# A decoder block on eight cores: its first loads split between SyncE's plain DMAs and GpSimd's converting DMAs

## The chip, the cores and the metric

The kernel runs on all 8 cores of one Trainium2 chip, one batch element on each core, with no communication between them. The metric is the device time in microseconds (us) of the slowest core; several executions are timed, and one more is recorded by the hardware profiler.

## The reference

Per batch element x is 2048 tokens by 1024 channels. One input projection gives queries, keys, values, gates and the inputs of a convolution branch. Cut to what matters here:

```python
proj = h @ w_in[l]                                   # (B,S,D_IN)
q, k, v, g_attn, glu, g_conv, gates = jnp.split(proj, SPLITS, axis=-1)
...
o = diff_attention(q, k, v, lam, rel_bias)            # 4 heads, two softmaxes each, causal
o = rms_norm(o, subln_w[l]) * (1.0 - lambda_init)
o = o.reshape(B, S, ATTN_WIDTH) * jax.nn.silu(g_attn)
y_attn = o @ w_attn_proj[l]
...
u = a * jax.nn.sigmoid(bgate)
u = causal_depthwise_conv(u, conv_w[l], conv_b[l])    # width 31
u = layer_norm(u, conv_ln_g[l], conv_ln_b[l])
u = jax.nn.silu(u) * jax.nn.silu(g_conv)
y_conv = u @ w_conv_proj[l] + b_conv_proj[l]
...
merged = jax.nn.sigmoid(gate_attn) * y_attn + jax.nn.sigmoid(gate_conv) * y_conv
out = merged @ w_out[l]
h = layer_norm(DEEPNORM_ALPHA * h + out, post_ln_g[l], post_ln_b[l])
```

All inputs are float32 in DRAM; the matmuls take bf16 operands.

## The kernel before

The kernel is written per engine. `ORDER` holds one string for each engine; each letter is the next piece of a list made in `pieces()`, and `tensor_program`, `scalar_program`, `vector_program`, `gpsimd_program` and `sync_program` emit their engine's instructions in that order. Pieces wait for each other through semaphores by name; `Queue.wait_ge` leaves out a wait that its engine has already made. An engine's own queue is strictly in order, waits included.

The work goes in three stages: the projections of v, q, k, the gates and the convolution's inputs (up to about 120 us); attention with the convolution branch between its steps; and the merge with the output projection and the final layer norm. Only the first is touched.

The transposed x is kept in SBUF as `xT`, bf16, 8 chunks of 128 channels by 2048 tokens; w_v as `wv`; the columns of w_in for q, k and attention gate of head 0 as `wh[0]`. For the first two blocks of 512 tokens (t = 0 and 1), x comes in four pieces of two chunks (k = 0 to 3), 512 KB of f32 each; w_v in four pieces of 512 KB, and w_head of head 0 in four pieces of 384 KB. A "quarter" below is piece k of all three for t = 0: 1408 KB of f32. GpSimd issues all of them (L1089, L1091, L1093) as DMAs that convert f32 to bf16 on the way, in this order:

```python
loads = [x for k in range(4) for x in (("x0", k), ("wv", k), ("wh0", k))] + [("x1", k) for k in range(4)]
loads += [("wab", 0), ("x", 2), ("x", 3), ("wab", 1), ("wh", 1), ("wgc",), ...
```

Of these, wgc (L1106) is the first that waits: for the last v unit, since it overwrites `wv`.

TensorE begins with seven accumulations side by side in seven PSUM banks: four v units (banks 4 to 7, wv against xT), and q, k and gate of head 0 (banks 1 to 3, xT against wh). `quarter(t, k, b)` (L523) runs the two matmuls of piece k into bank b. The string starts with 21 of them (k = 0 to 2), then "vvvvkqg" finishes each bank with k = 3: for t = 0 that is 14 matmuls for each k, 8 on wv and then 6 on wh. Piece k waits for its x piece and its weight piece (L526, L527). The same is then done for t = 1, mixed with other units (`unit`, L534: 8 matmuls each).

ScalarE and VectorE empty the PSUM banks: v units by turns (L725, L891), k on ScalarE (L731), q on VectorE (L897), the gate by a tanh on ScalarE (L716) and a product on VectorE (L825). Before the first v unit is done ScalarE has no work, and VectorE has only memsets (`setup`). SyncE's first DMAs are the small parameters (L1211 to L1216), and they wait for x2, the third block of x. ScalarE's table load is placed by the compiler at its first instruction.

`osb`, `rs`, `od`, `ssq`, `rstd`, `oab` are first written in attention; `sga` follows them in SBUF.

Of the kernel before, what the change touches and what calls it, by code (L numbers as in the profile page):

```python
# [10 lines left out]
F32 = mybir.dt.float32  # L11
# [14 lines left out]
NTB = 16  # L26
# [25 lines left out]
class Queue:  # L52
# [7 lines left out]
    def wait_ge(self, name, value):  # L60
# [13 lines left out]
NSGA = 4  # L74
NSL = 6
# [12 lines left out]
    "act": (  # L88
        "vvkgvkvbbvbglvkkbvbbbvbbbbbbbbbeeegeeeeeekeekeSeeeekeSoooeeSgeeeoooeeeeeeSkeeMeeeoooeeeeeeLeeReeoooeeyeegeyeyeyeekeeeegeeoooSeSekeekeoooeeeg"
        "SeSeekeeMeeeoooegeeeeeeLoeooeeReeyeygeyeeSyeeekeegeeeSooeoeSkeekeoooeeegeeekeeMeSeeoooegeeeeeeLoooeeReeyeegeyeyeeceeSyeeceeeeSgoooeeeeoocoSe"  # L90
        "eceeegeeeSceeoMeooeceegeeeLRoooyccycycccyccGGccGGGGGGGGGGGGGGGGGGGQGNGGQGQNGGNGGQGGGGGNQGGQGGGGNNGQGNGQGGGNGGGGGGGQGGGQNGGGGGNGQGGQGGGGNGNGQ"
        "NGQGGGGGGNGGGQZQZ"),
    "dve": (
        "0vvqgvvuvq1q2u3v46quv5guvuuuuuu7u8uuuuuygqyyyrlodsmrlgfoFTdsmCfqCFCMrqCloTdVsmfFqrlyTodgsAmAUqfUyFATUgyrAlodsmfFryoldgTsmfqFCMCrCClgTodVUsmq"
        "fFrlqodyTsAmUgAAqfUyFAUUTgyrlodsmfyrlodFgTCsmMqCfFCCgrlTodVsmqfFrlqoydTAgUAUsmAcfFycTUgArUolydsmcfrFlocdysmgfTcMCrFlcodCgCTsCmVfFAcrloUAccUd"
        "cTcsmcfAFUTAcUcccWwwwWWwWwWWwWwwwWRwWiWWRiwjhjhRwiWGWRjGDiwhwjWWWwWhwGwRGiDwDWjRiWjDhwRwhGGiWRjihWwwjWhWwwGWDwDWGWwRRiwjhWDwiDWwjWhwRWwWijhR"
        "WwWwijwWhwWRijhRiwWjHWwWhwWwHwWRnizzjRnizjzEE"),
    "pool": (
        "xxx1xxxxxxxxxxxxxxxxxxxxxYoQYpYoxQYpoQpSSSYoQSpYoQYpoQpYoQpoxSSQSpSYYoQpoQYYpoQpoSSSQSpccoQYpoxQpxYcYcYcoQxcpxSSScoxccQSpcxcxcxmmccmxcxxmxcx"
        "xmxmxxxmmmmrmrmmrmrmmmmrmrmrmmrmmmmrmrmmGmrGDmDmrmGmDmGrDmmrDmmmDrZZr"),  # L100
    "sp": (
        "12uuuuuuuuuuuuuuuunxxxxxssxxssxxssxxssxxssxxssxssssss"),
}
# [16 lines left out]
def pieces():  # L120
# [219 lines left out]
def build(T=SEQ, D=D_MODEL):  # L340
# [143 lines left out]
    def tensor_program(e):  # L484
# [7 lines left out]
        def wait_x(t, k=None):  # L492
            if t > 1:
                q.wait_ge("x%d" % t, 16)
            else:
                for i in range(4) if k is None else (k,):
                    q.wait_ge("x%d%d" % (t, i), 16)

        def wait_head(h):
            if h == 0:  # L500
                for k in range(4):
                    q.wait_ge("whp%d" % k, 16)
            else:
                q.wait_ge("wh_%d" % (h % 2), 16 * ((h + 1) // 2))
# [202 lines left out]
    def scalar_program(e):  # L707
# [106 lines left out]
    def vector_program(e):  # L814
# [476 lines left out]
```

## Time and profile before

| what | value |
|---|---|
| median of 3 runs | 632.45 us (631.72 to 657.91) |
| the profiled execution's own time | 631.76 us |
| its span, slowest core (core 4) | 630.0 us |
| spans of the eight cores | 627.3 to 630.0 us |
| TensorE busy | 593.0 us, 94% |
| mean granted TensorE clock of the cores | 0.992 to 0.997 |

Span is from the first to the last instruction of a core; the time of an execution holds 1.76 us more here. PE is TensorE's matmuls, PEld its weight loads, DVE is VectorE, ACT is ScalarE, POOL is GpSimd, SP is SyncE; a q behind a name is the engine's queue of DMA issues. PEclk is the granted TensorE clock as a share of 2.4 GHz. The GB/s of a view count the bytes that a DMA writes: a converting DMA reads twice as many. "To landing" is from the issue of a DMA until its data is complete.

### The profile page before, as it was taken

The numbers are of one execution on the slowest core, as the hardware profiler recorded it, in microseconds if no ns is written. First come the engines' busy times: TensorE is split into PE (matmuls) and PEld (weight loads), VectorE is DVE, ScalarE is ACT, GpSimd is POOL, SyncE is SP. The second block draws the span as 40 slices with busy tenths as digits, with TensorE's granted clock in tenths as the row PEclk, the third lists the DMA queues.
The fourth block names the chain that finished last, engine by engine and source line by source line (L and its number), as shares of the span: only waits on it lengthen the run. The fifth ranks groups of instructions, "written<-read, shape, count | busy, mean of one in ns | idle before, by whom it ended". The sixth has DMA issues, their size and how long they took to land.

```text
span 630.0 us, 12269 instructions; the slowest of 8 cores (627.3 to 630.0 us)
## 1 busy us (share of the span) xinstructions
PE 593.0 (94%) x4282; PEld 309.3 (49%) x4282; DVE 289.7 (46%) x524; ACT 302.0 (48%) x462; POOL 211.3 (34%) x214
## 2 busy tenths in 40 slices
PE   3799999999999999999999998799999999999993
PEld 1344444455555555555555553344444444477781
DVE  0113215213655457745655467732225346365476
ACT  0211111368797878777977664322123315324442
POOL 9000000003252315322433647364212322235964
PEclk9899999999999999999999999999999999999997
DMA  8997271011401111321011554629410033044432
GB/s 105 165 153 100 68 136 34 12 53 50 83 17 42 51 38 20 86 53 38 5 41 28 96 91 117 101 38 201 97 33 35 1 100 135 0 135 135 143 126 101
DMA packets 28320, 48.25 MB, mean 77 GB/s; under 512 B 6079, under 2 KB 19812, under 8 KB 27876
## 3 DMA queue, kind: packets, MB, share of 16 engines
q0 software_dynamic: 9152, 19.93, 20.7%
q1 hardware_dynamic: 19108, 27.54, 14.5%
q8 instruction: 36, 0.59, 0.4%
q14 instruction: 24, 0.20, 0.1%
HBM read 50.13 MB, written 8.39 MB: 93 GB/s over the span
## 4 chain that ended last, share of the span: by engine, by line
PE 82%; DMA 5%; DVE 4%; issue 3%; ACT 3%; POOL 2%; POOLq 0%; DVEq 0%; ACTq 0%
PE pd L508 49%; PE pd L621 9%; PE pd L672 9%; PE pd L601 5%; PE pd L563 4%; PE pd L531 3%; DMA wv<-w_v 3%; PE pd L591 2%; DMA wab<-w_ab 2%; DVE upad L948 1%; ACT th L716 1%; ACT pT L742 1%; ACT osb L750 1%; PE pd L629 1%; POOL upad L1155 0%
## 5 line engine op out<-in xcount | busy, mean ns | idle before, releaser
L742 ACT ACTIVATE pT<-pd 128x1024 bf16<-128x1024 f32 (+3 forms) x160 | 138.4, 900 | 37.5 <-PE pd L601 32.6
L508 PE MATMUL pd<-xT,wg 128*128 128x512 bf16 (+1 forms) x640 | 117.5, 336 | 1.9 <-DVE th L825 1.9
L508 PEld LDWEIGHTS pd<-xT,wg 128*128 128x128 bf16 x640 | 62.4, 98 | 51.4 <-issue 3.1
L789 ACT ACTIVATE sg<-pd 128x512 f32<-128x512 f32 (+1 forms) x80 | 39.1, 509 | 100.0 <-PE pd L508 76.4
L1180 POOL TENSOR_TENSOR mergedT<-sg,sg 128x512 bf16<-128x512 f32 (+1 forms) x40 | 46.8, 1173 | 104.5 <-DVE sg L1013 51.7
L621 PE MATMUL pd<-vaug,pT 128*128 128x130 bf16 x1088 | 80.2, 221 | 1.6 <-ACT osb L750 1.3
L508 PE MATMUL pd<-xT,wh 128*128 128x512 bf16 x336 | 79.5, 379 | 2.0 <-DVE oaT L1001 1.5
L621 PEld LDWEIGHTS pd<-vaug,pT 128*128 128x128 bf16 x1088 | 64.6, 98 | 27.8 <-issue 20.2
L716 ACT ACTIVATE th<-pd 128x512 f32<-128x512 f32 x48 | 28.4, 600 | 66.6 <-PE pd L508 53.9
L672 PE MATMUL pd<-wout,mergedT 128*128 128x512 bf16 x256 | 57.2, 379 | 0.0
L508 PE MATMUL pd<-xT,wab 128*128 128x512 bf16 x256 | 56.6, 379 | 0.5 <-DMA wab<-w_ab 0.5
L1160 POOL TENSOR_TENSOR osb<-osb,rs 128x512 f32<-128x512 f32 x16 | 18.9, 1182 | 95.9 <-DVE rs L962 95.9
L508 PEld LDWEIGHTS pd<-xT,wh 128*128 128x128 bf16 x336 | 30.5, 98 | 39.3 <-issue 8.4
L601 PE MATMUL pd<-qT,kT 64*128 64x512 bf16 (+3 forms) x320 | 48.1, 351 | 0.9 <-ACT pT L742 0.6
L1013 DVE SCALAR_TENSOR_TENSOR sg<-pd,bcp,sg 128x512 f32<-128x512 f32 (+1 forms) x40 | 25.4, 641 | 33.1 <-PE pd L508 28.7
L508 PEld LDWEIGHTS pd<-xT,wab 128*128 128x128 bf16 x256 | 24.8, 98 | 31.3 <-issue 1.5
L672 PEld LDWEIGHTS pd<-wout,mergedT 128*128 128x128 bf16 x256 | 24.9, 98 | 29.6 <-issue 0.9
L1011 DVE TENSOR_TENSOR sg<-pd,sg 128x512 f32<-128x512 f32 (+1 forms) x40 | 23.2, 579 | 33.6 <-PE pd L508 32.9
L1025 DVE SCALAR_TENSOR_TENSOR hres<-xres,pd 128x1024 f32<-128x1024 f32 x16 | 19.5, 1221 | 33.5 <-PE pd L672 29.4
L508 PE MATMUL pd<-oaT,wap 128*128 128x512 bf16 (+1 forms) x160 | 34.2, 336 | 0.0
L508 PE MATMUL pd<-upad,wcp 128*128 128x512 bf16 (+1 forms) x160 | 34.2, 336 | 0.0
L508 PE MATMUL pd<-xT,wv 128*128 128x512 bf16 x128 | 29.4, 379 | 3.7 <-DVE th L825 2.8
(121 smaller groups left out, 723.8 us busy)
## 6 DMA issues: line engine op xcount, KB each, us to landing
xres<-x SPq DMA_DIRECT2D x16, 512.0 KB, 6.0
y<-hres SPq DMA_DIRECT2D x14, 512.0 KB, 3.2
u<-upad SPq DMA_DIRECT2D x192, 33.8 KB, 1.9
wg<-w_gate POOLq DMA_DIRECT2D x8, 512.0 KB, 6.5
wh<-w_head POOLq DMA_DIRECT2D x3, 768.0 KB, 9.2
u<-upad SPq DMA_DIRECT2D x64, 33.7 KB, 1.9
xT<-xt POOLq DMA_DIRECT2D x8, 256.0 KB, 16.2
wab<-w_ab POOLq DMA_DIRECT2D x4, 512.0 KB, 17.9
```

What stands on the lines that cost most here:

```text
L508: ins = e.matmul(out, left(c), right(c), start=(c == 0), stop=(c == n - 1))
L563: ins = e.matmul(ps[FB][32 * gl:32 * gl + 32, :], w4[:, 4 * cc + gl, k, :], u4[sl][:, gl, 4 * k:4 * k + 512], start=(k == 0), stop=(k == N ...
L601: ins = e.matmul(ps[bank][:, 0:512 - c0], kT[hs][pr, j * 128:(j + 1) * 128], qT[hs][pr, t * 512 + c0:(t + 1) * 512], start=near(i) is None ...
L621: ins = e.matmul(ps[own][:, col:col + 130], pT[i % 4][:, c, (rr - r) * 128:(rr - r + 1) * 128], vaug[:, j, h, :], start=(j == 0 and first) ...
L672: ins = e.matmul(ps[bk[hf]][:, :], mergedT[ti % 2][:, c, r * 128:(r + 1) * 128], wout[:, c, hf * 512:(hf + 1) * 512], start=(c == 0), stop ...
L716: e.activation(out=th_of(*key), in_=bank, func=AF.Tanh, **more).then_inc(signals[kind], 1)
L742: e.activation(out=pT[i % 4][:, :, 0:ncol], in_=src[:, :, 0:ncol], func=AF.Exp, scale=SCALE).then_inc(signals["exp"], 1)
L789: e.activation(out=sg[p][plan.sg[ti, lo, m]][:, 0:w], in_=ps[plan.bank["mg", ti, lo, m][p]][:, 0:w], func=AF.Sigmoid).then_inc(signals["si ...
L1011: e.tensor_tensor(out=s, in0=bank, in1=s, op=ALU.mult).then_inc(signals["m1"], 1)
L1013: e.scalar_tensor_tensor(out=s, in0=bank, scalar=bcp[:, m:m + 1], in1=s, op0=ALU.add, op1=ALU.mult).then_inc(signals["m2"], 1)
L1025: e.scalar_tensor_tensor(out=hres[sl][:, :], in0=xres[k % NXR][:, :], scalar=ALPHA, in1=pdd[bk[0] // 2][:, :], op0=ALU.mult, op1=ALU.add, ...
L1180: e.tensor_tensor(out=mergedT[ti % 2][:, m, lo:lo + w], in0=sg[0][s][:, 0:w], in1=sg[1][s][:, 0:w], op=ALU.add).then_inc(signals["mt"], 1)
```

## The change

The first quarter (k = 0 of x for t = 0, of w_v and of w_head) goes another way. SyncE issues three plain DMAs at its start, f32 into three new buffers: `firstx` and `firstv` (128x2x512 f32) and `firsth` (128x2x384 f32), which lie where `osb` and its neighbours are written later. VectorE converts x into `xT` (`castx`, after its memsets), ScalarE converts w_v and then w_head into `wv` and `wh[0]` (`cast`, its two first instructions). TensorE's pieces with k = 0 wait for the conversions in place of the DMAs. GpSimd issues the rest as before, three DMAs fewer. TensorE's order stays as it is.

```diff
@@ ORDER @@
     "act": (
-        "vvkgvkvbbv...
+        "WWvvkgvkvbbv...
     "dve": (
-        "0vvqgvvuvq...
+        "0Xvvqgvvuvq...
     "pool": (
-        "xxx1xxxxxxxxxxxxxxxxxxxxxYoQ...
+        "xxx1xxxxxxxxxxxxxxxxxxYoQ...
     "sp": (
-        "12uuuuuuuuuuuuuuuunxx...
+        "fff12uuuuuuuuuuuuuuuunxx...
@@ pieces() @@
-    loads = [x for k in range(4) for x in (("x0", k), ("wv", k), ("wh0", k))] + [("x1", k) for k in range(4)]
+    loads = [x for k in range(1, 4) for x in (("x0", k), ("wv", k), ("wh0", k))] + [("x1", k) for k in range(4)]
@@ build() @@
+    A.p = epi_off
+    first = {"x": A.alloc("firstx", [128, 2, 512], F32), "wv": A.alloc("firstv", [128, 2, 512], F32), "wh": A.alloc("firsth", [128, 2, 384], F32)}
+    assert A.p <= sga_off
@@ tensor_program @@
                 for i in range(4) if k is None else (k,):
-                    q.wait_ge("x%d%d" % (t, i), 16)
+                    if (t, i) == (0, 0):
+                        q.wait_ge("castx", 1)
+                    else:
+                        q.wait_ge("x%d%d" % (t, i), 16)
+
+        def wait_wv(k):
+            if k == 0:
+                q.wait_ge("cast", no["cast", "wv"])
+            else:
+                q.wait_ge("wv%d" % k, 16)
+
+        def wait_wh0(k):
+            if k == 0:
+                q.wait_ge("cast", no["cast", "wh"])
+            else:
+                q.wait_ge("whp%d" % k, 16)
...
-            q.wait_ge("wv%d" % k if b > 3 else "whp%d" % k, 16)
+            (wait_wv if b > 3 else wait_wh0)(k)
@@ scalar_program @@
+            if kind == "cast":
+                what, = a
+                q.wait_ge("first_" + what, 16)
+                e.copy(out=(wv if what == "wv" else wh[0])[:, 0:2, :], in_=first[what][:, :, :]).then_inc(signals["cast"], 1)
@@ vector_program @@
+            if kind == "castx":
+                q.wait_ge("first_x", 16)
+                e.tensor_copy(xT[:, 0:2, cols(0)], first["x"][:, :, :]).then_inc(signals["castx"], 1)
@@ sync_program @@
+            if kind == "first":
+                what, = a
+                e.dma_start(out=first[what][:, :, :], in_={"x": xt0_d[0][0], "wv": wv_d[0], "wh": wh0_d[0]}[what]).then_inc(signals["first_" + what], 16)
```

TensorE at its very start, before (numbers behind a name are the buffer's; a wait names the semaphores: x00 and wv0 are the DMAs of x and w_v for k = 0, whp0 that of w_head):

```order
L531 MATMUL pd<-wv_65,xT_43 128x512 [waits x00,wv0]
L531 MATMUL pd<-wv_65,xT_43 128x512 x7
L531 MATMUL pd<-xT_43,wh_63 128x512 [waits whp0]
L531 MATMUL pd<-xT_43,wh_63 128x512 x5
L531 MATMUL pd<-wv_65,xT_43 128x512 [waits x01,wv1]
```

And TensorE at its start now:

```order
L551 MATMUL pd<-wv_65,xT_43 128x512 [waits castx,cast]
L551 MATMUL pd<-wv_65,xT_43 128x512 x7
L551 MATMUL pd<-xT_43,wh_63 128x512 [waits cast]
L551 MATMUL pd<-xT_43,wh_63 128x512 x5
L551 MATMUL pd<-wv_65,xT_43 128x512 [waits x01,wv1]
```

The matmuls and their order are the same; only what the first 14 wait for is another. ScalarE at its start, before:

```order
L725 CAST vaug_75<-pd 128x4x128 [waits unit] x2
L731 CAST kT_73<-pd 128x512 [waits unit]
L716 ACTIVATE th_86<-pd 128x512 [waits unit]
L725 CAST vaug_75<-pd 128x4x128 [waits unit]
L731 CAST kT_73<-pd 128x512 [waits unit]
```

And ScalarE at its start now:

```order
L745 CAST wv_65<-firstv_110 128x1024 [waits first_wv]
L745 CAST wh_63<-firsth_111 128x768 [waits first_wh]
L749 CAST vaug_75<-pd 128x4x128 [waits unit] x2
L755 CAST kT_73<-pd 128x512 [waits unit]
L736 ACTIVATE th_86<-pd 128x512 [waits unit]
```

Two conversions stand ahead of what was first. SyncE at its start now; before, its list began with the relb row:

```order
L1238 DMA firstx_109<-xt 128x1024
L1238 DMA firstv_110<-w_v 128x1024
L1238 DMA firsth_111<-w_head 128x768
L1241 DMA relb_116<-rel_bias 32x4 [waits x2]
L1242 DMA ohs_117<-onehot 33x384
```

Three DMAs have come in ahead of the wait for x2, and they wait for nothing.

## Rows read from the trace of the kernel before

**Rows 1.** The page's first line.

```profile
span 630.0 us, 12269 instructions; the slowest of 8 cores (627.3 to 630.0 us)
```

**Rows 2.** Timeline of TensorE, 9 to 45 us: start, busy, instruction, idle time before it.

```profile
9.48 3.57 PE L531 MATMUL pd<-wv,xT 128*128 128x512 bf16 x8 [9.48 <-DMA wv<-w_v]
...
15.41 1.91 PE L531 MATMUL pd<-wv,xT 128*128 128x512 bf16 x8
...
19.69 1.89 PE L531 MATMUL pd<-wv,xT 128*128 128x512 bf16 x8 [1.07 <-DMA wv<-w_v]
...
24.98 2.93 PE L531 MATMUL pd<-wv,xT 128*128 128x512 bf16 x8 [2.11 <-DMA wv<-w_v]
...
29.68 1.89 PE L531 MATMUL pd<-wv,xT 128*128 128x512 bf16 x8
```

**Rows 3.** By stretch: PE, PEld, DVE, ACT, POOL busy (x), granted clock, DMA share, GB/s.

```profile
24.00:27.00 3.00, 2.02 (x7) 0.87 (x8) 0.69 (x1) 0.71 (x1) 0.00 (x0) 0.78 1.15 163
29.70:77.50 47.80, 47.80 (x220) 21.35 (x219) 13.98 (x35) 8.17 (x15) 0.00 (x0) 1.00 0.73 113
```

**Rows 4.** By line: GpSimd's first DMA; w_v, w_head, k = 0; the same, k = 3.

```profile
L1089 POOL DMA_DIRECT2D xT<-xt x1: 915/915/915, 1.6 to 1.6; - x1
...
L1091 POOL DMA_DIRECT2D wv<-w_v x1: 557/557/557, 2.5 to 2.5; - x1
...
DMA to landing us min/median/max: 6.9/6.9/6.9
...
L1093 POOL DMA_DIRECT2D wh<-w_head x1: 536/536/536, 3.0 to 3.0; - x1
...
DMA to landing us min/median/max: 8.2/8.2/8.2
...
L1091 POOL DMA_DIRECT2D wv<-w_v x1: 546/546/546, 8.3 to 8.3; - x1
...
DMA to landing us min/median/max: 16.5/16.5/16.5
...
L1093 POOL DMA_DIRECT2D wh<-w_head x1: 536/536/536, 8.9 to 8.9; - x1
...
DMA to landing us min/median/max: 17.0/17.0/17.0
```

**Rows 5.** DMA queues, 590 to 625 us; line L1249, SyncE's plain loads of 512 KB.

```profile
q1 hardware_dynamic: 1296, 4.46, 35.3%
...
L1249 SPq DMA_DIRECT2D xres<-x x16: 327/386/736, 425.3 to 604.1; - x16
...
DMA to landing us min/median/max: 3.4/6.0/15.4
```

**Rows 6.** DMA queues (packets, MB, share of 16 engines) and an issue, 42 to 56 us.

```profile
q0 software_dynamic: 926, 1.84, 91.2%
q1 hardware_dynamic: 458, 0.26, 15.0%
...
lamt<-lambda_qk SPq DMA_DIRECT2D x1, 128.0 KB, 14.5
```

**Rows 7.** Timelines of VectorE and ScalarE at their starts; a group of the page.

```profile
1.17 0.17 DVE L829 MEMSET identf<- 128x128 f32 x1 [1.17 <-PEq L346]
...
25.68 0.69 DVE L891 CAST vaug<-pd 128x512 bf16<-128x512 f32 x1 [23.41 <-PE pd L531]
...
26.29 1.28 ACT L725 ACT_TABLE_LOAD   x1 [26.29 <-PE pd L531]
...
L742 ACT ACTIVATE pT<-pd 128x1024 bf16<-128x1024 f32 (+3 forms) x160 | 138.4, 900 | 37.5 <-PE pd L601 32.6
```

**Rows 8.** Timeline, 41 to 92 us: SyncE's first DMA, two starts of TensorE.

```profile
41.52 0.39 SPq L1211 DMA_DIRECT2D relb<-rel_bias  x1
...
46.52 1.89 PE L508 MATMUL pd<-wv,xT 128*128 128x512 bf16 x8
...
91.84 27.79 PE L508 MATMUL pd<-xT,wab 128*128 128x512 bf16 x128 [0.54 <-DMA wab<-w_ab]
```

More of the change, by code:

```diff
@@ L88 @@
     "act": (
[L89 to L92, printed above, removed]
+        "WWvvkgvkvbbvbglvkkbvbbbvbbbbbbbbbeeegeeeeeekeekeSeeeekeSoooeeSgeeeoooeeeeeeSkeeMeeeoooeeeeeeLeeReeoooeeyeegeyeyeyeekeeeegeeoooSeSekeekeoooee"
@@ L93 @@
+        "egSeSeekeeMeeeoooegeeeeeeLoeooeeReeyeygeyeeSyeeekeegeeeSooeoeSkeekeoooeeegeeekeeMeSeeoooegeeeeeeLoooeeReeyeegeyeyeeceeSyeeceeeeSgoooeeeeooco"
+        "SeeceeegeeeSceeoMeooeceegeeeLRoooyccycycccyccGGccGGGGGGGGGGGGGGGGGGGQGNGGQGQNGGNGGQGGGGGNQGGQGGGGNNGQGNGQGGGNGGGGGGGQGGGQNGGGGGNGQGGQGGGGNGN"
+        "GQNGQGGGGGGNGGGQZQZ"),
     "dve": (
-        "0vvqgvvuvq1q2u3v46quv5guvuuuuuu7u8uuuuuygqyyyrlodsmrlgfoFTdsmCfqCFCMrqCloTdVsmfFqrlyTodgsAmAUqfUyFATUgyrAlodsmfFryoldgTsmfqFCMCrCClgTodVUsmq"
@@ L95 @@
[L95 to L97 removed]
+        "0Xvvqgvvuvq1q2u3v46quv5guvuuuuuu7u8uuuuuygqyyyrlodsmrlgfoFTdsmCfqCFCMrqCloTdVsmfFqrlyTodgsAmAUqfUyFATUgyrAlodsmfFryoldgTsmfqFCMCrCClgTodVUsm"
@@ L98 @@
+        "qfFrlqodyTsAmUgAAqfUyFAUUTgyrlodsmfyrlodFgTCsmMqCfFCCgrlTodVsmqfFrlqoydTAgUAUsmAcfFycTUgArUolydsmcfrFlocdysmgfTcMCrFlcodCgCTsCmVfFAcrloUAccU"
+        "dcTcsmcfAFUTAcUcccWwwwWWwWwWWwWwwwWRwWiWWRiwjhjhRwiWGWRjGDiwhwjWWWwWhwGwRGiDwDWjRiWjDhwRwhGGiWRjihWwwjWhWwwGWDwDWGWwRRiwjhWDwiDWwjWhwRWwWijh"
+        "RWwWwijwWhwWRijhRiwWjHWwWhwWwHwWRnizzjRnizjzEE"),
     "pool": (
-        "xxx1xxxxxxxxxxxxxxxxxxxxxYoQYpYoxQYpoQpSSSYoQSpYoQYpoQpYoQpoxSSQSpSYYoQpoQYYpoQpoSSSQSpccoQYpoxQpxYcYcYcoQxcpxSSScoxccQSpcxcxcxmmccmxcxxmxcx"
@@ L100 @@
-        "xmxmxxxmmmmrmrmmrmrmmmmrmrmrmmrmmmmrmrmmGmrGDmDmrmGmDmGrDmmrDmmmDrZZr"),
+        "xxx1xxxxxxxxxxxxxxxxxxYoQYpYoxQYpoQpSSSYoQSpYoQYpoQpYoQpoxSSQSpSYYoQpoQYYpoQpoSSSQSpccoQYpoxQpxYcYcYcoQxcpxSSScoxccQSpcxcxcxmmccmxcxxmxcxxmx"
+        "mxxxmmmmrmrmmrmrmmmmrmrmrmmrmmmmrmrmmGmrGDmDmrmGmDmGrDmmrDmmmDrZZr"),
     "sp": (
-        "12uuuuuuuuuuuuuuuunxxxxxssxxssxxssxxssxxssxxssxssssss"),
+        "fff12uuuuuuuuuuuuuuuunxxxxxssxxssxxssxxssxxssxxssxssssss"),
 }
@@ L140, in pieces @@
           "o": each("out", range(NTB))}
-    act = {"v": each("v_act", V_ACT), "k": each("k", k), "g": each("t_ga", each("ga", ga)), "b": each("t_b", each("b", mt)),
+    act = {"W": each("cast", ("wv", "wh")), "v": each("v_act", V_ACT), "k": each("k", k), "g": each("t_ga", each("ga", ga)), "b": each("t_b", each("b", mt)),
            "c": each("t_gc", each("gc", gates["act"])), "y": each("t_y", each("y", tc)), "l": [("lam",)], "e": each("exp", range(len(STEPS))),
@@ L160, in pieces @@
             "G": each("gain_pool", range(8, 12)), "D": each("add_pool", range(8, 14)), "Z": [("added", a, 0), ("added", a, 1)]}
-    sp = {"1": [("small",)], "2": [("gscr",)], "u": each("u4", tc), "n": [("ln",)], "x": each("ldx", range(NTB)),
+    sp = {"f": each("first", ("x", "wv", "wh")), "1": [("small",)], "2": [("gscr",)], "u": each("u4", tc), "n": [("ln",)], "x": each("ldx", range(NTB)),
           "s": each("st", [(k, 0) for k in blocks] + [(a, 0), (a, 1), (b, 0), (b, 1)])}
@@ L433, in build @@
     sga = [A.alloc("sga", [128, 512], F32) for _ in range(NSGA)]
+    sga_off = A.p - NSGA * 2048
+    A.p = epi_off
+    first = {"x": A.alloc("firstx", [128, 2, 512], F32), "wv": A.alloc("firstv", [128, 2, 512], F32), "wh": A.alloc("firsth", [128, 2, 384], F32)}
+    assert A.p <= sga_off
     A.p = ycf_off
@@ L468, in build @@
     kinds = sorted({item[0] for e in ENGINES for item in order[e]})
-    loads = (["x0%d" % k for k in range(4)] + ["x1%d" % k for k in range(4)] + ["x2", "x3"] + ["wv%d" % k for k in range(4)] +
-             ["whp%d" % k for k in range(4)] + ["wh_0", "wh_1", "wab_0", "wab_1", "wgc_in", "wcp_in", "wap_in"] +
+    loads = (["x0%d" % k for k in range(1, 4)] + ["x1%d" % k for k in range(4)] + ["x2", "x3"] + ["wv%d" % k for k in range(1, 4)] +
+             ["whp%d" % k for k in range(1, 4)] + ["wh_0", "wh_1", "wab_0", "wab_1", "wgc_in", "wcp_in", "wap_in"] +
              ["wg%d" % m for m in range(8)] + ["wo%d" % c for c in range(KC)] + ["u4_0", "u4_1", "bias_in", "small_in", "gscr_out", "bt_in",
-             "ln_in"] + ["xres%d" % i for i in range(NXR)] + ["y%d" % i for i in range(NSL)])
+             "ln_in", "first_x", "first_wv", "first_wh"] + ["xres%d" % i for i in range(NXR)] + ["y%d" % i for i in range(NSL)])
     stack = ExitStack()
@@ L501, in wait_head @@
                 for k in range(4):
-                    q.wait_ge("whp%d" % k, 16)
+                    wait_wh0(k)
             else:
@@ L539, in unit @@
                 for k in range(4):
-                    q.wait_ge("wv%d" % k, 16)
+                    wait_wv(k)
             elif what == "gc":
@@ L721, in scalar_program @@
         for kind, *a in order["act"]:
-            if kind == "v_act":
+            if kind == "cast":
+                what, = a
+                q.wait_ge("first_" + what, 16)
+                e.copy(out=(wv if what == "wv" else wh[0])[:, 0:2, :], in_=first[what][:, :, :]).then_inc(signals["cast"], 1)
+            elif kind == "v_act":
                 n, = a
@@ L827, in vector_program @@
         for kind, *a in order["dve"]:
-            if kind == "setup":
+            if kind == "castx":
+                q.wait_ge("first_x", 16)
+                e.tensor_copy(xT[:, 0:2, cols(0)], first["x"][:, :, :]).then_inc(signals["castx"], 1)
+            elif kind == "setup":
                 e.memset(identf[:, :], 1.0)
@@ L1208, in sync_program @@
         for kind, *a in order["sp"]:
-            if kind == "small":
+            if kind == "first":
+                what, = a
+                e.dma_start(out=first[what][:, :, :], in_={"x": xt0_d[0][0], "wv": wv_d[0], "wh": wh0_d[0]}[what]).then_inc(signals["first_" + what], 16)
+            elif kind == "small":
                 q.wait_ge("x2", 16)
```

2 lines of the change are left out of this document (1 added, 1 removed).

## The prediction

> **What bounds the kernel now.** I read the page first: a span of 630.0 us [rows 1], with TensorE busy for 94% of it. The change touches only the first loads, so the second view is TensorE's timeline of the first 45 us. It shows four stages of 14 matmuls for t = 0 [rows 2]. The first begins at 9.48 us, when w_v's piece has landed. It takes until 15.41: 5.93 us, or 0.42 us a matmul. The second runs at double pace. The third starts at 19.69 after 1.07 us without work, the fourth at 24.98 after 2.11 us, both released by a DMA of w_v. The fourth takes 4.70 us again, until 29.68. In that stretch the granted clock is down to 0.78 of full [rows 3], so part of it ran at 1.2 GHz: it fell behind the gap of 2.11 us. From 29.70 to 77.50 TensorE is busy in every one of 47.80 us, 220 matmuls, 0.217 us each, at clock 1.00 [rows 3]. A stage of 14 at 2.4 GHz is thus 14 x 0.217 = 3.04 us.
>
> So the end of the kernel hangs on TensorE's stream, and the stream hangs on the loads only up to 29.68 us. What the change is worth is how far it moves that moment, if nothing later eats it. Without any gap and with one slow stage, the four stages need 5.93 + 3 x 3.04 = 15.05 us; now they take 29.68 - 9.48 = 20.20 us.
>
> Third, the DMAs by line [rows 4]. For k = 0, w_v lands at 2.5 + 6.9 = 9.4 us and w_head at 3.0 + 8.2 = 11.2. For k = 3 they land at 8.3 + 16.5 = 24.8 and at 8.9 + 17.0 = 25.9. Issue is long over by then; it is the transfers that queue, and the DMA engines are full (share 1.15 [rows 3]). Three quarters of 1.44 MB (1408 KB) of f32 in 25.9 - 11.2 = 14.7 us make 0.295 MB/us, 4.9 us a quarter.
>
> **The change part by part.** I take the terms against the profiled execution, 631.76 us, which lies 0.7 us under the shown median of 632.45.
>
> *Bytes and rate.* The same f32 bytes are read. SyncE's plain queue moves 4.46 MB in 35.3% of 35 us [rows 5], that is in 12.4 us: 0.36 MB/us. The first quarter would take 1.44 / 0.36 = 4.0 us of all engines in place of 4.9, which saves 0.9 us. SyncE can issue at about 1.2 us, as VectorE starts at 1.17 [rows 7], and GpSimd's first DMA went at 1.6 [rows 4], another 0.4. So the last pieces (k = 3) come up to 1.3 us earlier: w_v at 23.5, w_head at 24.6. The lower end is zero, if the start of the DMA engines is what costs. Below it: nothing, unless the doubled bytes written to SBUF cost more than they do in rows 5.
>
> *When w_v's first piece is there.* Until it lands, x and w_v together are 1.05 MB. A DMA has a fixed part: the fastest plain load of 512 KB took 3.4 us [rows 5], less 0.52 / 0.36 = 1.45 for its bytes, 1.95 us. For the kernel's first loads it was more: 9.4 - 1.6 - 1.05 / 0.295 = 4.2 us [rows 4]. SyncE has the engines alone for about 1 us (0.36 MB), then GpSimd's quarter k = 1 is beside it. The share of the plain queue is unknown. Half would move the other 0.69 MB in 0.69 / 0.18 = 3.8 us; a third in 5.8 us. For the third speaks the only stretch with both queues at work, where the plain one got 458 of 1384 packets [rows 6]. The bounds: early 1.2 + 1.95 + 1 + 3.8 = 8.0 us, late 1.2 + 4.2 + 1 + 5.8 = 12.2 us. I take 10.4, a little above the middle of 10.1, for rows 6.
>
> The Trainium skill (DMA: Bandwidth & Descriptors, Queues, rings and completion order) says that each DMA engine takes its queues in turn, a packet from each. By equal turns the plain queue would have about half and w_v would land at 8 to 10.2 us, which puts the estimate at the fast end worked out below, near 628.7 us. Rows 6 agree with turns but not with equal ones: 458 packets to 926.
>
> *The conversions.* VectorE's of x is two of its 128x512 casts at 0.69 us [rows 7], up to 1.4 us; x lands ahead of w_v by half of 1.05 MB, over 1.4 us at any of these rates, so it is covered. Without that cover it would cost up to 1.4 us. ScalarE is idle until 26.29 us, where its table load of 1.28 us begins only as the released instruction is reached [rows 7]. Now that load follows the landing of w_v: 1.28 us, then the conversion of 128x1024, like the exp of that size 0.90 us [rows 7]. So TensorE starts 2.2 us after the landing: at 12.6 (between 10.2 and 14.4). The conversion of w_head (128x768, about 0.7 us) ends well before TensorE wants it, 3.4 us after its start, as long as w_head lands within some 5 us of w_v; 0.39 MB at a third is 3.2 us. The table load vanishes from 26.29, where it covered nothing: bank 5 is not wanted again before 30 us.
>
> *TensorE.* From a start at 12.6: the first stage at 1.2 GHz to 18.5; k = 1 has been there since about 15 (to 21.6), k = 2, landed before about 20, to 24.6; then k = 3, whose w_v came at 23.5 to 24.8, to 27.7. There is no gap over 0.2 us ahead of the fourth stage, so the clock has no reason to fall there. The sum is 12.6 + 15.05 = 27.65 against 29.68: 2.0 us earlier. Fast end: with a start at 10.2 the loads decide; w_v at 23.5 plus 3.04 is 26.6, 3.1 us earlier. Slow end: 14.4 + 15.05 = 29.5, 0.2 us earlier.
>
> *Order of other work.* GpSimd issues three DMAs fewer, and what follows goes out 2 us sooner, but those DMAs wait for bandwidth, not for issue: nothing. SyncE's wait for x2 has its three new DMAs ahead of it, issued by about 3 us; x2 landed at 41.5 [rows 8]: nothing is delayed. VectorE's conversion stands ahead of its first cast of a v unit (25.68 [rows 7]), and is done 15 us before it.
>
> *Does the gain last?* TensorE runs without a wait to 77.5. The one block of x that it might catch is x2, landed by 41.5 and used at 46.52: 5 us of slack. The next wait on a DMA is 0.54 us at 91.84, for wab [rows 8]; that DMA stands behind wgc, which waits for TensorE's own v units, so it moves along. All later waits are of engines in TensorE's wake. I let the whole 2.0 us through: 631.76 - 2.0 = 629.8.
>
> **The rivals.**
>
> *The plain loads are served late (slower).* One mechanism: GpSimd's converting DMAs crowd out SyncE's, and TensorE starts late; the place is the wait ahead of its first matmul. Its point: the start passes 29.68 - 15.05 = 14.6 us, that is w_v lands after 12.4. For it: a plain DMA of 128 KB issued into the full engines took 14.5 us to land [rows 6]. Against it: those queued behind GpSimd's backlog of megabytes, while here SyncE issues first. Price: with 14.5 us, w_v lands at 1.6 + 14.5 = 16.1, TensorE starts at 18.3, ends the stages at 33.4, 3.7 us late: 635.4. A start at 16 gives +1.4.
>
> *The gap and the slow clock stay (no change).* TensorE starts early, at 10 or 11, works off k = 0 to 2 and waits for k = 3 as now; the fourth stage takes 4.70 us. For it: the gap of 2.11 us was followed by a lower clock. Against it: one slow stage and two fast ones from 10.5 last until 22.5, and w_v comes at 23.5, a gap of 1.0 us, like that of 1.07 at 19.69, behind which the pace did not fall. If k = 3 comes no earlier, the gap is 2.3 us: 24.8 + 4.7 = 29.5, 631.6 us.
>
> *Gained and given back (no change).* TensorE is 2 us ahead at 30 us and meets a load that is not, or an attention stage whose exp on ScalarE is the limit. For it: the 0.54 us wait at 91.84. Against it: the slack of 5 us at x2, and that waits behind 77.5 follow TensorE. Time: 631.5.
>
> *VectorE's copy holds up GpSimd (no gain in the DMA term).* If GpSimd's issues stood still during the 1.4 us conversion, k = 3 would be issued 1.4 us later, at 9.7 instead of 8.3, still some 14 us ahead of its landing: hidden, and a part of the cases above. The Trainium skill (SBUF — State Buffer, The "DVE blocks DMA" trap) says that such a copy locks GpSimd out of writing descriptors; no row here shows it, as VectorE does no such copy while GpSimd issues.
>
> **How the numbers follow.** Forecast 0.58, with its own range 628.5 to 631.3. Served late 0.22, gap and clock stay 0.10, given back 0.10. The time is the forecast's, 629.8 us. The range takes in the fast end, 631.76 - 3.1 = 628.7 with half a microsecond of scatter, and reaches into the late case and over the median's own offset of 0.7 us: 628.2 to 633.8. Nothing here reaches 2% (12.6 us), about what a measurement of this kernel can tell from no change: of the 29.68 us, 15.05 are matmuls and at least 8 us the first transfer, and the late case costs 3.7 us. So within 2%: 0.97; faster and slower each get what is left, slower a little more for the late case.
>
> **What would show it.** In the changed profile: TensorE's first matmul at 12.6 us (10.2 to 14.4), released by ScalarE's conversion, which has the table load ahead of it; stage one at 0.42 us a matmul, no gap over 1 us behind it, clock 1.00 from about 18.5; w_v of k = 3 landing at 23.5 to 24.8; the first matmul for t = 1 at 27.7. The wait of 0.54 us for wab still there, 2 us sooner. Wrong would be a start beyond 14.6, a low clock between 20 and 30, or a t = 1 start that is early while the span is not shorter.

## The result, and the profile after

Over 22 runs each the changed kernel takes 631.05 us (median) and the kernel before 632.19. The ratio is 0.9981, with a 95% interval of 0.9972 to 0.999: 1.2 us less, between 0.6 and 1.8. The prediction was 2.0 us less. The ratios leave out those executions in which one die as a whole ran slowly at a lower granted clock; either kernel had some.

The changed kernel's spans, core by core, with the granted clock (of before, [rows 1] gives 627.3 to 630.0 us):

```profile
core 0: 625.3 us, clock 0.995
core 1: 628.1 us, clock 0.996
core 2: 626.9 us, clock 0.996
core 3: 623.8 us, clock 0.996
core 4: 625.0 us, clock 0.996
core 5: 627.5 us, clock 0.996
core 6: 629.0 us, clock 0.992
core 7: 625.2 us, clock 0.996
```

The medians of the two dies fall from 628.8 and 628.6 us to 626.1 and 626.4, by 2.7 and 2.2; the slowest core only from 630.0 to 629.0. The slowest core is another one now, core 6, and it alone has the lower clock. Which core is slowest is not fixed: over the changed kernel's 22 executions seven different cores were.

TensorE's timeline of the first 30 us on core 6, in the columns of [rows 2]:

```profile
9.82 3.57 PE L551 MATMUL pd<-wv,xT 128*128 128x512 bf16 x8 [9.82 <-ACT wv L745]
13.19 2.26 PE L551 MATMUL pd<-xT,wh 128*128 128x512 bf16 x6
15.28 1.89 PE L551 MATMUL pd<-wv,xT 128*128 128x512 bf16 x8
...
18.30 1.89 PE L551 MATMUL pd<-wv,xT 128*128 128x512 bf16 x8
...
22.28 1.67 PE L551 MATMUL pd<-wv,xT 128*128 128x512 bf16 x7 [0.79 <-DMA wv<-w_v]
...
25.30 1.89 PE L551 MATMUL pd<-wv,xT 128*128 128x512 bf16 x8
```

The start is released by ScalarE's conversion. Stages two and three follow without a gap, and the fourth waits 0.79 us for w_v. The work for t = 1 starts at 25.30 us; in [rows 2] it was 29.68. But [rows 2] are of core 4, where before had its longest gap and the low clock. Read on all eight cores, t = 1 starts at 26.01 to 29.68 us before, 27.28 on average, and at 24.87 to 26.68 now, 25.69 on average: 1.6 us sooner. It is not the first matmul that comes sooner: that one starts at 10.28 us on average, against 9.23 before. What comes sooner are the last loads. The piece of w_v for k = 3 lands at 22.37 us on average, against 23.84, and fewer and shorter gaps stand in between. The attention stage starts 117.96 us in on average before and 116.22 now, 1.7 us sooner.

What stands ahead of that start, in timelines of the same core: SyncE's issues, VectorE's and ScalarE's conversions.

```profile
1.06 0.39 SPq L1238 DMA_DIRECT2D firstx<-xt  x1
1.50 0.42 SPq L1238 DMA_DIRECT2D firstv<-w_v  x1
1.97 0.43 SPq L1238 DMA_DIRECT2D firsth<-w_head  x1
...
5.07 0.80 DVE L854 CAST xT<-firstx 128x1024 bf16<-128x1024 f32 x1 [2.80 <-DMA firstx<-xt]
...
7.33 1.28 ACT L745 ACT_TABLE_LOAD   x1 [7.33 <-DMA firstv<-w_v]
8.63 1.04 ACT L745 CAST wv<-firstv 128x1024 bf16<-128x1024 f32 x1
9.98 0.83 ACT L745 CAST wh<-firsth 128x768 bf16<-128x768 f32 x1 [0.31 <-DMA firsth<-w_head]
```

And busy time by stretch on core 6 (columns as in [rows 3]), then the DMA queues from 2 to 10 us:

```profile
2.00:3.00 1.00, 0.00 (x0) 0.00 (x0) 0.22 (x4) 0.00 (x0) 1.00 (x2) 1.00 0.83 233
3.00:4.00 1.00, 0.00 (x0) 0.00 (x0) 0.00 (x0) 0.00 (x0) 1.00 (x4) 1.00 0.95 332
```

```profile
q1 hardware_dynamic: 432, 1.44, 69.8%
q0 software_dynamic: 278, 0.31, 30.1%
```

In 2 to 10 us the plain queue moved its 1.44 MB and the converting one wrote 0.31 MB, which is 0.62 MB read: 2.06 MB of inputs. Core 4 of the kernel before read 1.54 MB by 10 us: its single microseconds from 3 to 10 write at 39, 126, 143, 97, 94, 118 and 152 GB/s, 0.77 MB in all, and a converting DMA reads twice that. The first two of these rows:

```profile
3.00:4.00 1.00, 0.00 (x0) 0.00 (x0) 0.00 (x0) 0.00 (x0) 1.00 (x4) 1.00 0.48 39
4.00:5.00 1.00, 0.00 (x0) 0.00 (x0) 0.00 (x0) 0.00 (x0) 1.00 (x3) 1.00 1.14 126
```

To be seen are 78 and 252 GB/s read, where core 6 of the changed kernel reads at least 332 in the first. These are two different cores, though, and cores differ. Over all eight, the kernel before has read 1.60 MB by 10 us on average and the changed kernel 1.98: 0.38 MB more, 1.3 us of transfer at 0.295 MB/us (an estimate from these rows).

Where core 6 lost its lead: VectorE's timeline near 60 us, TensorE's, and its busy time by stretch:

```profile
60.07 0.23 DVE L894 TENSOR_SCALAR subw<-subw 128x128 f32<-128x128 f32 x1 [3.38 <-DMA bcp<-b_conv_proj]
...
60.93 0.68 DVE L924 CAST qT<-pd 128x512 bf16<-128x512 f32 x1
```

```profile
61.76 7.03 PE L528 MATMUL pd<-wv,xT 128*128 128x512 bf16 x24 [2.49 <-DVE qT L924]
```

```profile
61.00:66.00 5.00, 4.24 (x12) 1.62 (x13) 1.21 (x3) 1.28 (x3) 0.00 (x0) 0.66 0.54 101
```

The first row is VectorE's lamq piece. It stands in VectorE's order ahead of the cast of q for t = 3, and waits for all seven small DMAs, the last being bcp. TensorE needs the bank that this cast empties, and stands 2.49 us; behind that gap the clock is 0.66 over 61 to 66 us, and 24 matmuls take 7.03 us where the other cores take 5.34. Before had the same wait on six cores, 0.4 to 1.9 us, but not on core 4, whose rows the prediction used.

### The profile page after: what moved, and what is told of

Its sections match the earlier page's. It is cut to its first block, busy times and chain, and to the rows that moved or that the text cites. A ratio compares the mean times of both kernels' runs of the same rounds, so it can differ in the third digit from the quotient of the medians.

```text
span 629.0 us, 12214 instructions; the slowest of 8 cores (623.8 to 629.0 us)
## 1 busy us (share of the span) xinstructions
PE 586.7 (93%) x4221; PEld 309.3 (49%) x4282; DVE 290.3 (46%) x525; ACT 304.0 (48%) x464; POOL 210.2 (33%) x211
## 4 chain that ended last, share of the span: by engine, by line
PE 73%; DMA 9%; issue 5%; DVE 4%; ACT 4%; POOL 4%; SPq 1%; POOLq 0%; DVEq 0%; ACTq 0%
PE pd L528 43%; PE pd L641 9%; PE pd L692 9%; PE pd L621 5%; DMA xT<-xt 5%; PE pd L583 4%; DMA bcp<-b_conv_proj 2%; PE pd L611 2%; DMA wout<-w_out 2%; DVE upad L975 1%; ACT th L736 1%; POOL xT L1116 1%; ACT pT L766 1%; ACT osb L774 1%; PE pd L649 1%
## 5 line engine op out<-in xcount | busy, mean ns | idle before, releaser
L528 PE MATMUL pd<-xT,wh 128*128 128x512 bf16 x310 | 74.1, 379 | 4.8 <-DVE oaT L1028 1.9
L1038 DVE TENSOR_TENSOR sg<-pd,sg 128x512 f32<-128x512 f32 (+1 forms) x40 | 23.1, 578 | 33.6 <-PE pd L528 32.9
```

What stands on the lines that cost most here:

```text
L528: ins = e.matmul(out, left(c), right(c), start=(c == 0), stop=(c == n - 1))
L1038: e.tensor_tensor(out=s, in0=bank, in1=s, op=ALU.mult).then_inc(signals["m1"], 1)
```

## The experiments

All were timed against the kernel before on the same chip. "t = 1" is the start of the first matmul for t = 1, as a mean over the eight cores of the profiled execution.

| kernel | ratio to before | 95% interval | t = 1, us |
|---|---|---|---|
| changed kernel, first measurement | 0.9981 | 0.9972 to 0.999 | 25.69 |
| lamq later, changed kernel | 0.9968 | 0.9955 to 0.998 | 25.42 |
| lamq later, before | 0.9996 | 0.9987 to 1.0006 | 26.29 |
| early table load, changed kernel | 0.9994 | 0.9984 to 1.0004 | 25.25 |
| three plain DMAs from GpSimd | 0.9996 | 0.9986 to 1.0006 | 26.20 |
| lamq later and wab2 first, changed kernel | 0.9956 | 0.9943 to 0.997 | 25.18 |
| the same two moves, before | 0.997 | 0.9959 to 0.9981 | 26.16 |
| the two moves, two quarters from SyncE | 1.0006 | 0.9997 to 1.0015 | 27.02 |
| changed kernel again | 0.9977 | 0.9968 to 0.9987 | 25.05 |
| two moves and early table load | 0.9939 | 0.9926 to 0.9951 | 25.79 |
| two moves, plain DMAs from GpSimd | 0.9958 | 0.9946 to 0.997 | 26.88 |
| small DMAs earlier, changed kernel | 1.0048 | 1.0031 to 1.0065 | 25.57 |

The four rows after the first shared a chip, the next four another, the last three a third (there before took 633.16 us, against 630.8 on the two others). Positions are compared within a set only. Each start of t = 1 is of one execution. The same instructions up to t = 1 gave 27.28, 26.29 and 26.16 us in the kernel before, and 25.05 to 25.69 in the changed one, so a difference of half a microsecond between sets says little.

**Does the wait at 60 us eat the gain?** The edit, in the changed kernel, moves `6` (lamq, on VectorE) seven letters back, behind the cast of q for t = 3, and `l` (lam, on ScalarE, which waits for lamq) further back too:

```diff
-        "WWvvkgvkvbbvbglvkkbvbbbvbbbb...
+        "WWvvkgvkvbbvbgvkkbvbbbvblbbb...
-        "0Xvvqgvvuvq1q2u3v46quv5guvuuu...
+        "0Xvvqgvvuvq1q2u3v4quv5guv6uuu...
```

> The changed kernel, with VectorE's lamq piece put three casts and products later, behind q of head 0, t = 3, and ScalarE's lam further back. Theory 1 (a gain at 30 us is given back where VectorE waits for the last small DMA, bcp, and holds the cast that empties TensorE's bank): the wait of TensorE for that cast, 0.2 to 2.5 us on five of eight cores near 60 us, is gone, and with it the fall of the clock behind the longest; the time is 1.0 to 2.0 us under the changed kernel's, 629.0 to 630.0 where before is 632.2. Rival (the wait is only slack that a later one takes over, such as wab's at 89 us): that wait grows by as much, and the time stays within 0.5 us of 631.05.

Measured: 0.9968. The wait for q's cast is gone on all cores, as theory 1 wanted. TensorE's waits for wab2 are now:

```profile
89.28 27.79 PE L528 MATMUL pd<-xT,wab 128*128 128x512 bf16 x128 [2.06 <-DMA wab<-w_ab]
```

That is core 1; cores 2, 5 and 7 show 1.49, 0.32 and 2.20 us, and cores 0, 3, 4 and 6 none. So half of the cores handed the lead on to the next wait, as the rival said. The changed kernel itself stands at 0.9981 and, measured again below, at 0.9977. So this is 0.6 to 0.8 us less, with intervals that overlap: less than expected, and not settled by this run.

The same move in the kernel before:

> The kernel before, with the same move of lamq and lam. Theory 1: before has waits of 0.4 to 1.9 us at that place on six cores, but none on its slowest, core 4 of the profile, whose time was lost at 22 to 30 us; so it gains less than the changed kernel does, 0.3 to 1.0 us, and the change is worth more with the move (2 us or more) than without it (1.2 us). Rival (the move is worth the same in both): both gain equally and the difference stays 1.2 us.

Measured: 0.9996, no difference. There too the lead went into waits for wab2, 0.6 to 1.4 us on cores 0, 3, 4, 6 and 7. Core 7 also shows the clock, in its timeline: the third stage waits 2.07 us and then runs slowly.

```profile
19.00 3.12 PE L531 MATMUL pd<-wv,xT 128*128 128x512 bf16 x8 [2.07 <-DMA wv<-w_v]
```

**Both waits gone.** To the first edit comes a swap in GpSimd's loads:

```diff
-    loads += [("wab", 0), ("x", 2), ("x", 3), ("wab", 1), ("wh", 1), ("wgc",), ("wab", 2), ("wab", 3), ...
+    loads += [("wab", 0), ("x", 2), ("x", 3), ("wab", 1), ("wh", 1), ("wab", 2), ("wgc",), ("wab", 3), ...
```

> The changed kernel with lamq moved as in the first experiment, and wab2 issued ahead of wgc. Theory 1 continued (the gain of lamq alone ended, on cores 1, 2, 5 and 7, in waits of 0.3 to 2.2 us for wab2 at 87 to 89 us, which is queued behind the 2 MB of wgc and behind its wait for the last v unit): wab2 is issued at about 72 us, lands before 85, no wait for it is left on any core, the attention stage starts on all cores within 113 to 115.5 us where it was 114 to 117, and the time is 1.0 to 2.0 us under that of lamq alone, a ratio to before of 0.993 to 0.996. Rival (the slower cores are slow for another cause, a shared memory side, and find their next wait): wab2's wait is gone and a wait for wgc or x takes over, the ratio stays at 0.997.

Measured: 0.9956. wab2 is issued at 69 to 71 us and lands 5 to 6 us later, in place of 74 to 75 and 11 to 14 us in the changed kernel beside it. Core 1's row of its line, with its time to landing:

```profile
L1126 POOL DMA_DIRECT2D wab<-w_ab x1: 528/528/528, 71.1 to 71.1; - x1
DMA to landing us min/median/max: 5.3/5.3/5.3
```

No core waits for it, and attention starts at 113.4 to 115.4 us, 114.33 on average against 115.25 in the changed kernel measured again beside it. The two moves are worth 0.9977 - 0.9956, 1.3 us, with intervals that just overlap. Most of it is the slowest core's: over all executions of the two kernels in this set its span falls from 627.8 to 626.6 us on average, and the mean of the eight cores from 625.9 to 625.3.

> The kernel before with the same two moves. Theory 1: with nothing behind it to eat a lead, the time follows the start of t = 1, 27.3 us on average and up to 29.7 on the slowest core in before against 25.7 and 26.7 in the changed kernel; so before gains less from the moves, ratio 0.997 to 1.000, and lies 1.5 to 3 us behind the changed kernel with the moves. Rival: the moves are worth the same in both, and the difference stays at 1.2 us.

Measured: 0.997, so the moves are worth 1.9 us in the kernel before. The kernel before was to gain less and to lie 1.5 to 3 us behind; it gains no less and lies 0.9 us behind (0.9956 / 0.997; medians 628.25 and 629.14 us), so the rival held. Without the moves the change is worth 1.4 us on the same chip. The intervals do not tell 0.9 from 1.4, and with the moves those of the two kernels overlap, so the size of the change is not known better than this. As far as they tell, the two waits cost both kernels about alike and did not hide the change.

> The changed kernel once more, on the same chip as the others, so that the size of the change and of each move is read within one set. Both theories: 0.997 to 0.999 of before; TensorE waits near 60 us for the cast of q behind lamq on four or more cores, and near 89 us for wab2 on some.

Measured: 0.9977, with both kinds of wait as expected (0.5 to 1.3 us for the cast on five cores, 0.2 to 0.9 for wab2 on four). Within this set t = 1 starts at 25.05 us against 26.16 in the kernel before with the moves (which stand behind t = 1): 1.1 us, and the time differs by 1.4.

**Is it TensorE's start, or the landing of k = 3?** The edit lets ScalarE load its table early:

```diff
+                if what == "wv":
+                    q.wait_ge("setup", 1)
+                    e.copy(out=lams[:, 4:6], in_=mhalf[:, 0:2])
```

> The changed kernel, with a copy of 2 columns on ScalarE ahead of its wait for w_v, so that the table load of 1.28 us runs at about 2.3 us. Theory 2 (from the second gap on the landing of the k = 3 pieces sets the moment when the stages for t = 0 end, not the start of TensorE): TensorE starts 1.3 us sooner, at 8.5 to 9.8 on the cores, the gap ahead of the fourth stage grows from 0.3-1.5 to 1.5-2.5 us, t = 1 starts at 25 to 26.5 as now, and the time stays within 0.5 us, or is up to 1 us worse where the clock falls in the longer gap. Rival (TensorE's start is the term that counts, as the prediction's sum had it): t = 1 starts 1 us sooner and the time is 0.8 to 1.3 us less.

ScalarE and TensorE on core 0, timelines:

```profile
2.35 1.28 ACT L746 ACT_TABLE_LOAD   x1 [2.35 <-DVE u L868]
3.65 0.19 ACT L746 COPY lams<-mhalf 128x2 f32<-128x2 f32 x1
6.84 1.04 ACT L748 CAST wv<-firstv 128x1024 bf16<-128x1024 f32 x1 [3.00 <-DMA firstv<-w_v]
```

```profile
8.03 3.57 PE L551 MATMUL pd<-wv,xT 128*128 128x512 bf16 x8 [8.03 <-ACT wv L748]
...
17.60 1.89 PE L551 MATMUL pd<-wv,xT 128*128 128x512 bf16 x8 [0.51 <-DMA wv<-w_v]
...
21.48 1.67 PE L551 MATMUL pd<-wv,xT 128*128 128x512 bf16 x7 [0.70 <-DMA wv<-w_v]
```

TensorE starts 1.3 us sooner, and new gaps ahead of the third and fourth stage take it back: t = 1 starts at 25.25 us against 25.42 in the same set. Theory 2 holds for the loads. The time, 0.9994, is that of before. In the profiled execution core 3, the slowest, waits 1.98 us for q's cast near 60 us and then takes 7.03 us for 24 matmuls. With the two moves that place is gone:

> The changed kernel with lamq moved, wab2 ahead of wgc, and the table load of ScalarE ahead of the wait for w_v. Theory 2 (the landing of k = 3 sets the end of the stages): TensorE starts 1.3 us sooner than with the two moves alone, the gaps ahead of the third and fourth stage take most of it, t = 1 starts 0 to 0.5 us sooner, and the time is within 0.6 us of that of the two moves (ratio 0.995 to 0.9965). Rival (with nothing behind it to eat the lead, TensorE's start counts in full): 1 us less, ratio 0.994 or lower.

Measured: 0.9939, lower than theory 2 said and at the value that the rival gave. It lies 3.9 us under the kernel before, the lowest ratio of all here. But it was not timed beside the kernel with the two moves alone, the intervals meet (0.9926 to 0.9951, 0.9943 to 0.997), and this chip was slower for before. Its t = 1 is no sooner than with the moves alone on the other chip (25.18). The early start also has a risk of its own: on core 0 TensorE stands 2.09 us ahead of the third stage, and the clock behind that is 0.66 over 18 to 23 us. Whether the early table adds to the moves stays open.

**The queue or the form?** Here GpSimd issues the three plain DMAs, ahead of its others:

```diff
     "pool": (
-        "xxx1xxx...
+        "fffxxx1xxx...
     "sp": (
-        "fff12uuuu...
+        "12uuuu...
```

> The changed kernel, with the three plain f32 DMAs issued by GpSimd ahead of its others and not by SyncE; the conversions by VectorE and ScalarE stay. Theory 3 (the gain comes from the earlier issue and from the second queue with its shorter way to the first byte): the first quarter lands at 9 to 11 us, as in before, TensorE starts at 11 to 12.5, GpSimd's later DMAs go out 2 us later, k = 3 lands as in before or up to 0.9 us sooner, and the time is 631.5 to 633. Rival (plain f32 pieces move faster than converted ones, and this alone is the gain): k = 3 lands 0.9 us or more sooner and the time is as the changed kernel's, 631.

Measured: 0.9996. TensorE starts at 10.4 to 11.6 us, and t = 1 starts at 26.20 us, against 26.29 for the converting DMAs (the kernel before with lamq later) and 25.42 for SyncE's in the same set. The fourth stage starts at 23.18 us on average, 23.28 with converting DMAs and 22.41 with SyncE. So the plain form alone brings 0.1 us, not 0.9 (w_v of k = 3 lands at 23.03 us on average, 23.10 with converting DMAs, 22.27 with SyncE's). Core 6 of this run, in the columns of [rows 3]:

```profile
2.00:3.00 1.00, 0.00 (x0) 0.00 (x0) 0.22 (x4) 0.00 (x0) 1.00 (x3) 1.00 0.00 0
3.00:4.00 1.00, 0.00 (x0) 0.00 (x0) 0.00 (x0) 0.00 (x0) 1.00 (x2) 1.00 0.71 209
```

Issued by GpSimd, plain or converting, next to nothing moves before 3 us on any core; issued by SyncE, 86 to 213 GB/s move from 2 to 3 us. By 10 us the eight cores of this set have read 1.71 MB on average with converting DMAs, about 1.8 with plain ones from GpSimd and 2.08 with SyncE's. Half a microsecond of the lead is the earlier issue itself (1.06 us against 1.59); ScalarE's queue was not tried. Theory 3 held for the time, and its rival fell.

> The changed kernel with both moves, and the three plain f32 DMAs issued by GpSimd and not by SyncE. Theory 3 (the plain form saves transfer time, and the second queue with its earlier issue saves about as much again): t = 1 starts at 25.5 to 26.5 us, 0.5 to 1.0 us later than with SyncE (25.2), and the time lies between the two moves on the kernel before (0.997) and on the changed one (0.9956). Rival (only the queue matters): ratio 0.997 or above.

Measured: 0.9958, t = 1 at 26.88 us. Beside it, with SyncE and the early table, 25.79 and 0.9939: 1.2 us of time for 1.1 us of t = 1. The two runs differ in two things, the queue and the early table, and t = 1 lies beyond the 25.5 to 26.5 us that were expected. The expected place between 0.997 and 0.9956 was taken from another set, so this run supports the order and not the sizes.

**More of the same.** The second quarter also goes through SyncE, ScalarE and VectorE:

> The changed kernel with both moves, and with the second quarter (k = 1) also brought by SyncE as f32 and converted by VectorE and ScalarE. Theory 3 (plain f32 pieces take 4.0 us of the engines where converted ones take 4.9): k = 3 of w_v lands 0.5 to 1.0 us sooner still, at 21.5 to 22.3 us on average, t = 1 starts as much sooner, and the time is 0.5 to 1.0 us less than with one quarter. Rival (the second quarter's conversion comes late, as ScalarE's queue and its wait are serial and SyncE's queue gets the smaller share beside GpSimd's): w_v of k = 1 is ready at 15 us or later, TensorE waits for it, and t = 1 starts no sooner.

Measured: 1.0006, 2.9 us slower than with one quarter (631.16 against 628.25). Core 5's timelines of VectorE, ScalarE and TensorE:

```profile
13.54 0.69 DVE L858 CAST xT<-secondx 128x1024 bf16<-128x1024 f32 x1 [6.79 <-DMA secondx<-xt]
...
16.60 1.05 ACT L748 CAST wv<-secondv 128x1024 bf16<-128x1024 f32 x1 [5.38 <-DMA secondv<-w_v]
17.79 1.89 PE L554 MATMUL pd<-wv,xT 128*128 128x512 bf16 x8 [1.67 <-ACT wv L748]
```

The rival held. From 10 to 20 us on core 5 the plain queue moves 1.18 MB and the converting one reads 1.96, 0.31 MB/us together, about as before. But GpSimd's k = 2 now moves at the same time as SyncE's k = 1, which TensorE wants first: w_v of k = 2 lands at 15.7 to 17.1 us, and ScalarE gets k = 1 at 15.3 to 16.8, where with one quarter it landed at 12.9 on average. Nor does k = 3 come sooner: 22.0 us on average, against 21.8. Two queues share the engines; they do not keep the order of need.

**The small DMAs earlier.** SyncE's small loads wait for x10 in place of x2:

```diff
             elif kind == "small":
-                q.wait_ge("x2", 16)
+                q.wait_ge("x10", 16)
```

> The changed kernel as it is, but SyncE's small DMAs wait for the first piece of x for t = 1 (x10, about 26 us) and not for x2 (about 41 us). Theory 1 (lamq waits for the landing of these DMAs): bcp lands by 45 us, lamq runs without a wait before 58 us, TensorE's wait near 60 us is gone as with lamq moved, x for t = 1 and wab0 land up to 1 us later without being waited for, and the ratio is 0.996 to 0.9975. Rival (the small DMAs in the middle of the large ones push x2, x3 or wab1 behind TensorE's need): a wait of over 1 us for one of those, and 0.998 or more.

Measured: 1.0048, 3.0 us slower than the kernel before. TensorE on core 6, and the queues from 26 to 42 us:

```profile
49.08 3.57 PE L528 MATMUL pd<-wv,xT 128*128 128x512 bf16 x8 [5.82 <-DMA xT<-xt]
```

```profile
q0 software_dynamic: 1600, 1.98, 91.3%
q1 hardware_dynamic: 976, 0.32, 14.3%
```

The wait near 60 us is gone, as theory 1 said, but all eight cores wait 1.5 to 5.8 us for x2, as the rival said, and on seven of them the clock falls in this wait or just behind it. 0.32 MB in 976 packets cost far more than their bytes: the converting queue wrote 1.98 MB in this stretch, and 2.54 MB on core 6 of the changed kernel.

## Why the prediction came out

**The time**, 629.8 us forecast, 2.0 less than the profiled run of before: measured 631.05 against 632.19, 1.2 less. The sign, the range (628.2 to 633.8) and "nothing reaches 2%" held. The size is 0.8 us too large, and both moments under it are off. The moment to be moved was put 2.4 us too late (29.68 against 27.28 on average), and the moment it moves to 2.0 us too late (27.7 against 25.69). That the two errors nearly cancel, and leave a gain of the right order, is luck.

**The moment to be moved, 29.68 us.** This is the step that failed. It was read on core 4 alone, where a gap of 2.11 us was followed by the low clock. On average before reaches t = 1 at 27.28 us, and in two later sets at 26.2 to 26.3. On core 4 itself the move was 4.6 us, to 25.04.

**When w_v is there: 10.4 us** (8.0 to 12.2). ScalarE had it at 6.5 to 8.9 us on the eight cores, 7.33 on core 6, on five of them below the early bound. Two guesses were at fault. The fixed part of a first load is not 4.2 us with SyncE: bytes flow at 233 GB/s in the third microsecond. GpSimd's queue is slow to start, so on core 6 the plain one had 432 of 710 packets until 10 us, not the third of [rows 6]. The rule of the Trainium skill (DMA: Bandwidth & Descriptors, Queues, rings and completion order) pointed to the nearer end, 8 to 10.2 us; the trace has 6.5 to 8.9.

**The conversions.** 2.2 us from landing to start was expected, 2.5 measured (1.28 of table load and 1.04 of conversion, and the hand-over). x was covered: its conversion ended at 5.9 us. Right.

**TensorE from 12.6 to 27.7 us with no gap.** It starts at 8.98 to 11.34, and seven of eight cores have a gap of 0.3 to 1.6 us ahead of the fourth stage; the loads decide, which was the fast end of the prediction. Their third and fourth stages still run at full clock. The first matmuls take 0.42 us each, as forecast, but the clock rises before the stage ends, so that it takes 5.1 us on average and not 5.93. And k = 3 comes earlier than the forecast's 23.5: w_v at 21.6 to 23.1 us, 1.5 us sooner than before on average where up to 1.3 was expected (in the next set 0.8).

**The rate term, 0.9 us of the 1.3.** Refuted: issued by GpSimd, the plain form gives 0.1 us. The rate was read from 590 to 625 us, where the queue's DMAs are six stores and only three loads, so it is not a rate of loads alone. The gain is the start-up, about 0.4 MB more by 10 us, and in these runs only SyncE's queue gave it.

**"The gain lasts."** On average it does: 1.6 us at t = 1, 1.7 at the start of attention. The step named x2 and wab as the only loads ahead, and missed the small DMAs, whose wait core 4 did not show. On the profiled run's slowest core that wait and the clock behind it cost 2.49 + (7.03 - 5.34) = 4.2 us. Both kernels gain from removing it and wab's (1.3 and 1.9 us), so it did not take the change's gain in particular.

**The rivals.** Served late: no core started beyond 11.34 us, and the point was 14.6. The gap and the clock stay: fell, apart from the gap. Given back: true of single cores, with a mechanism that it did not name. GpSimd held up by VectorE's copy: it happens (below), and no cost of it shows.

## What to carry to other kernels

Read a start-up on every core before taking a moment from it: the slowest core of one execution may owe its place to one gap and the clock behind it. A second DMA queue paid here because the first was slow to start, and for the very first pieces alone; the next pieces on it fell behind in the order of need. And look for the in-order waits on small, late transfers downstream: moving one cheap piece behind the cast that frees a bank, and one load ahead of a larger one, was worth as much here as the change itself.

## What the runs showed of the hardware

VectorE's f32 to bf16 copy in SBUF holds up GpSimd's DMA issue. On core 4 of the changed kernel the copy ran from 4.97 to 5.66 us, and the issue beside it took 0.99 us where others of the line take 0.55:

```profile
4.80 0.99 POOL L1118 DMA_DIRECT2D wv<-w_v  x1
5.78 0.54 POOL L1120 DMA_DIRECT2D wh<-w_head  x1
...
6.99 0.55 POOL L1118 DMA_DIRECT2D wv<-w_v  x1
```

The rule of the Trainium skill cited in the prediction (SBUF — State Buffer, The "DVE blocks DMA" trap) says this, and the trace agrees, with 0.44 us: the issue ends 0.13 us after the copy does. On cores 1, 2, 5 and 6 the copy itself takes 0.76 to 0.80 us in place of 0.69. No cost of either shows: the piece issued at 4.80 us lands 12.8 us later, at 17.60, and core 6, where no issue of w_v was stretched, has it at 17.61.

The granted clock fell behind gaps of 2.11 us (before, core 4), 2.49 (changed, core 6), 1.98 (early table, core 3), 2.07 (before with lamq later, core 7) and 2.09 (the moves with the early table, core 0), at about 1.7 us each. Gaps as long were followed by full speed elsewhere: 2.03 us ahead of 15.39 us on core 0 of before, 2.55 to 2.93 us on cores 4, 6 and 7 at 14 to 18 us with two quarters from SyncE, and 2.06 and 2.20 us ahead of 89.3 us on cores 1 and 7 with lamq later, where the clock is 1.00 over 89 to 94 us.

The clock also fell where there was no such gap. On core 7 of before it is 0.57 over 153 to 157 us, after 3 us in which TensorE was busy for 1.91; on core 1 with both moves, the slowest of that execution, it is 0.57 over 152 to 156 us, after 2 us with 1.02 of work. So the length of the last gap alone does not tell whether the clock falls. What else decides it was not tried.
